# A hybrid decoder layer on eight cores: 64-row score products in two banks, a 64x64 last inverse level, and another first stage

## The edit

- Scores: KK[:, 0] holds all 128 rows of hi, KK[:, 1] of lo, Q2 likewise. A step `sc` now makes both maps of a key group: three products (hi hi, lo hi, hi lo) of 64 rows for each map, rows 0 to 63 and 64 to 127 in turn, map 0 into a PJ bank and map 1 into a TB bank. The row maximum of both maps is taken at once. Evictions of `dk` and `dq` become one ScalarE and one VectorE instruction.
- Last inverse level: y multiplies A[64:128, 0:64] by U's upper right quarter, z2 T[0:64, 0:64] by the result; copies of 64x256, and a plain copy in place of the masked one.
- First stage: the transposes of x go round four banks (TB and ZB), freed by halves. The norm row and ident are waited for alone; six constants follow behind x tile 1; eleven behind tile 12; keys and diag behind tile 15.
- Tables: `sc` at 4 places 0.81 apart instead of 8 places 1.0 apart; ba's lag 1.91 instead of 1.613; ba 2 is moved by 1.21, xb 5 by -1.67 instead of -3.072; other lags and offsets change a little.

```diff
-STARTS = (0, 85.42, 157.503, 232.486)
-CHAINS = ((60.997, 119.86), (46.231, 107.844), (45.778, 108.927), (44.251, 96))
-SCORES = (68.476, 55.563, 55.834, 55.078)
-LAG = {"x_load": 0.652, "x_norm": 0.669, "x_step": 2.47, "ba": 1.613, "gates": 1.666, "w_load": 0.33, "w": 2.2, "tap":
-       0.612, "tap_step": 0.4, "silu": 2.5, "gb": -2.004, "gbm": 0.345, "gram": 1.33, "grama": 0.816, "gdump": 2.076,
-       "gread": 4.814, "tv": 3.161, "sub": 4.203, "tput": 15.417, "tget": 21.423, "oq": 2.471, "e2": 1.443, "gq":
-       4.809, "expand": 2.459, "ofin": 3.398, "sc": 1.0, "map": 4.133, "ex": 4.465, "pr": 9.981, "prg": 11.623,
-       "prg_step": 0.64, "pt": 14.3, "pt_step": 0.643, "pv": 17.802, "pvf": 19.524, "wol": -10.194, "oin": 0.438, "on":
-       1.106, "ota": 1.182, "oa": 5.98, "oa_step": 3.013, "obn": 1.151, "w_low": 0.93, "wo": -5.521, "wo_step": 2.015}
-SHIFT = {"tensor": {"s2": 0.152, "pv": -0.322},
-         "scalar": {"xq": 1.21, "prg": -1.27, "xb": -0.337, "tk": 0.09, "e2": 0.522},
-         "vector": {"convb": 0.175},
+STARTS = (0, 85.42, 157.52, 232.49)
+CHAINS = ((60.95, 119.86), (47.4, 107.84), (45.78, 109.14), (44.25, 96))
+SCORES = (68.48, 55.56, 55.81, 55.08)
+LAG = {"x_load": 0.65, "x_norm": 0.82, "x_step": 2.47, "ba": 1.91, "gates": 1.67, "w_load": 0.33, "w": 2.2, "tap":
+       0.61, "tap_step": 0.4, "silu": 2.5, "gb": -2.16, "gbm": 0.5, "gram": 1.33, "grama": 0.82, "gdump": 0.97,
+       "gread": 4.75, "tv": 4.73, "sub": 5.09, "tput": 15.42, "tget": 21.42, "oq": 2.47, "e2": 1.44, "gq": 4.81,
+       "expand": 2.46, "ofin": 3.4, "sc": 0.81, "map": 4.13, "ex": 4.46, "pr": 9.98, "prg": 11.62, "prg_step": 0.64,
+       "pt": 14.2, "pt_step": 0.64, "pv": 17.8, "pvf": 19.52, "wol": -10.19, "oin": 0.46, "on": 1.11, "ota": 0.82,
+       "oa": 5.98, "oa_step": 3.01, "obn": 1.15, "w_low": 0.92, "wo": -5.52, "wo_step": 2.02}
+SHIFT = {"tensor": {"s2": 0.15, "pv": -0.32},
+         "scalar": {"xq": 1.21, "prg": -1.27, "xb": -0.34, "e2": 0.52},
+         "vector": {"convb": 0.17},
          "gpsimd": {"sub": 6.54},
          "sync": {}}
 
 
...
@@ -209,9 +209,9 @@
 
         for t in range(OT):
             base = at + SCORES[h] + t * (LAG["pv"] + 0.2)
+            for b in range(NG):
+                add(base + LAG["sc"] * b, "sc", h, t, b)
             for m in range(2):
-                for b in range(NG):
-                    add(base + LAG["map"] * m + LAG["sc"] * b, "sc", h, t, m, b)
                 add(base + LAG["map"] * m + LAG["ex"], "ex", h, t, m)
             add(base + LAG["pr"], "pr", h, t)
...
-TURN_UNITS = {}
-for _step in SCHEDULE:
-    if _step[0] == "xb":
-        for _half in range(2):
-            TURN_UNITS["xb", _step[1], _half] = len(TURN_UNITS)
-    elif _step[0] in ("gates", "tv", "tk", "oq", "pt", "ota", "otb"):
-        TURN_UNITS[_step] = len(TURN_UNITS)
-TURN_KEYS = list(TURN_UNITS)
+TURN_BANKS = [[], [], [], []]
+
+
+def place_turned():
+
+    other = 0
+    for step in SCHEDULE:
+        if step[0] == "xb":
+            for half in range(2):
+                TURN_BANKS[(2 * step[1] + half) % 4].append(("xb", step[1], half))
+        elif step[0] in ("gates", "tv", "tk", "oq", "pt", "ota", "otb", "sc"):
+            TURN_BANKS[other].append((*step[:3], 1, step[3]) if step[0] == "sc" else step)
+            other = 1 - other
+
+
+place_turned()
...
             if key[0] in ("ota", "otb"):
@@ -576,7 +590,7 @@
 
         def score_count(h, t, m, b):
 
-            return 5 * (2 * (OT * h + t) + m) + b + 1 + (b == NG - 1)
...
 
         def pj_bank(key):
             b, n = PJ_PLACES[key]
...
-            return TB[n % 2], turned[n % 2], n // 2 + 1
+            b, n = TURN_PLACES[key]
+            return (TB[b] if b < 2 else ZB[b - 2]), turned[b], n + 1
 
         def turn_wait(pe, key):
 
-            n = TURN_UNITS[key]
-            if n >= 2:
-                pe.wait_ge(*turn_freed(TURN_KEYS[n - 2]))
+            b, n = TURN_PLACES[key]
+            if n:
+                pe.wait_ge(*turn_freed(TURN_BANKS[b][n - 1]))
 
         def sq_wait(pe, key):
...
@@ -634,13 +648,14 @@
         @block.sync
         def _(sp):
             sp.dma_start(xs[:, 0, :], x_d[0:P, :]).then_inc(x_in[0], 16)
-            for dst, src in ((ident[:], c_ident), (nwrow, norm_w.to_broadcast([P, D])), (wba, wba_d),
-                             (alog, a_log.to_broadcast([P, H])), (dtb, dt_bias.to_broadcast([P, H])),
-                             (headc[:], c_head), (cw[:], conv_d), (tri[:], c_tri)):
-                sp.dma_start(dst, src).then_inc(const_in, 16)
+            for dst, src in ((nwrow, norm_w.to_broadcast([P, D])), (ident[:], c_ident)):
+                sp.dma_start(dst, src).then_inc(pre_in, 16)
+            const = [(wba, wba_d), (alog, a_log.to_broadcast([P, H])), (dtb, dt_bias.to_broadcast([P, H])),
+                     (headc[:], c_head), (cw[:], conv_d), (tri[:], c_tri)]
+            assert len(const) == CONST
 
             late = [(after[:], c_after), (upto[:], c_upto), (block_[:], c_block), (id16[:], c_id16),
-                    (level_f, c_level), (diag[:], c_diag), (keys[:], c_keys),
+                    (level_f, c_level),
...
@@ -654,9 +669,15 @@
 
                     wait(sp, x_n, i - 3)
                     sp.dma_start(xs[:, i % 4, :], x_d[i * P:(i + 1) * P, :]).then_inc(x_in[i % 4], 16)
-                    if i == 5:
+                    if i == 1:
+                        for dst, src in const:
+                            sp.dma_start(dst, src).then_inc(const_in, 16)
+                    if i == NT - 4:
                         for dst, src in late:
                             sp.dma_start(dst, src).then_inc(late_in, 16)
+                    if i == NT - 1:
+                        for dst, src in ((keys[:], c_keys), (diag[:], c_diag)):
+                            sp.dma_start(dst, src).then_inc(keys_in, 16)
                 elif kind == "wl":
...
-                                       start=True, stop=True)
+                        if v < LEVELS - 1:
+                            mm = pe.matmul(SQ[:, c * P:(c + 1) * P], A[:, GC * g + c, :], TU[:, g % 2, 1, c, :],
+                                           start=True, stop=True)
+                        else:
+
+                            mm = pe.matmul(SQ[0:64, c * 64:(c + 1) * 64], A[64:P, GC * g + c, 0:64],
+                                           TU[64:P, g % 2, 1, c, 64:P], start=True, stop=True)
                     mm.then_inc(sq_mm, 1)
                 elif kind == "z2":
                     h, g, v = a
@@ -933,7 +959,8 @@
...
                             mm.then_inc(z_mm, 1)
                     else:
                         for c in range(GC):
-                            mm = pe.matmul(ZB[0][:, c * P:(c + 1) * P], T_[:, c, :], Ys[:, c, :], start=True, stop=True)
+                            mm = pe.matmul(ZB[0][0:64, c * 64:(c + 1) * 64], T_[0:64, c, 0:64],
+                                           Y2[:, c * 64:(c + 1) * 64], start=True, stop=True)
                         mm.then_inc(z_mm, 1)
                 elif kind == "s1":
                     h, i = a
...
                         pe.matmul(OO, AQ[:, c, :], vn[:], start=True, stop=True).then_inc(o2_mm, 1)
                 elif kind == "sc":
-                    h, t, m, b = a
-                    key = (kind, *a)
+                    h, t, b = a
                     first, n = key_groups(t)[b]
 
-                    pe.wait_ge(kq_lo, 2 * (max(kq_unit(("dk", h, b)), kq_unit(("dq", h, 0))) + 1))
-                    pj_wait(pe, key)
-                    dst, done, _ = pj_bank(key)
-                    for q, start in ((QA, True), (QB, False)):
-                        mm = pe.matmul(dst[:, 0:n * P], q[:, m, t * P:(t + 1) * P], KK[:, m, first * P:(first + n) * P],
-                                       start=start, stop=not start)
-                    mm.then_inc(done, 1)
+                    pe.wait_ge(kq_lo, max(kq_unit(("dk", h, b)), kq_unit(("dq", h, 0))) + 1)
+                    pj_wait(pe, (kind, h, t, 0, b))
+                    turn_wait(pe, (kind, h, t, 1, b))
+                    banks = (pj_bank((kind, h, t, 0, b)), turn_bank((kind, h, t, 1, b)))
+                    for p, (q_part, k_part) in enumerate(((0, 0), (1, 0), (0, 1))):
+                        for m in range(2):
+                            rows = slice(64 * m, 64 * m + 64)
...
@@ -1066,6 +1094,9 @@
                         act.wait_ge(done, n)
                         a_(xTh[:, 4 * half:4 * half + 4, i * P:(i + 1) * P],
                            src[:].rearrange("p (k n) -> p k n", k=4)).then_inc(x_hi, 1)
+                    if i == 0:
+                        act.wait_ge(const_in, 16 * CONST)
+                        a_(wbah, wba, scale=W_SCALE).then_inc(ba_hi, 1)
                 elif kind == "w":
...
                     key = (kind, h, b)
-                    n = kq_unit(key)
                     src, done, value = pj_bank(key)
                     act.wait_ge(done, value)
 
```

(70 more changed lines are left out.)

69 lines of the change are left out of this document (42 added, 27 removed).

## What the kernel has to compute

```python
def hybrid_layer(x, ...):                 # L 2048 tokens, D 1024, 4 + 4 heads of 128
    h = rmsnorm(x, norm_w)
    proj = h @ w_in                       # gq gk gv gz gb ga | dq dk dvv dz
    # group A: gated DeltaNet
    gq, gk, gv = split(silu(causal_depthwise_conv(concat(gq, gk, gv), conv_w)))
    # l2norm of gq, gk; beta = sigmoid(gb); g = -exp(a_log) * softplus(ga + dt_bias)
    # per chunk: m = strict(k_beta k^T * decay); t_inv = (I + m)^-1; u = t_inv v_beta; ...
    # chunk after chunk: v_new = u - w S; o = q_dec S + a_qk v_new; S = S * exp(g_last) + k_dec^T v_new
    # group B: differential attention, q and k split 2 x 64, causal, with a distance penalty
    s = einsum("bqhcd,bkhcd->bhcqk", q, k) * scale + bias      # two maps c a head
    p = softmax(s); p = p[c=0] - lam * p[c=1]; o_b = p @ v
    return x + concat(norm(o_a) * silu(gz), norm(o_b) * silu(dz)) @ w_out
# and a last rmsnorm
```

## Baseline

| | |
|---|---|
| median of 3 runs | 845.41 us (844.82 to 846.81) |
| profiled execution | 845.97 us, its slowest core's span 844.2 us |
| spans of the 8 cores | 829.5 to 844.2 us, mean granted clock 0.964 to 0.975 |
| busy on core 3 | TensorE 731.5, weight loads 543.4, VectorE 524.2, ScalarE 346.8, GpSimd 228.7 us |

### Profiler output for the unedited kernel

The page is one execution under the profiler, slowest core; times in us unless marked ns, Lnnn a source line. Parts: engine busy times, 40 slices in busy tenths (PEclk is TensorE's granted clock), DMA queues, the critical chain, the costliest instruction groups (busy, mean ns, idle before and its releaser), DMA issues.

```text
span 844.2 us, 16236 instructions; the slowest of 8 cores (829.5 to 844.2 us)
## 1 busy us (share of the span) xinstructions
PE 731.5 (87%) x6093; PEld 543.4 (64%) x6093; DVE 524.2 (62%) x1209; ACT 346.8 (41%) x766; POOL 228.7 (27%) x472
## 2 busy tenths in 40 slices
PE   2769868987799998999989889999899889986785
PEld 1546635676666655899656548896675469985642
DVE  3566773667588567455885675666875554556715
ACT  4355343345446333344463333353633332444411
POOL 1121134361121456201211754111216361102011
PEclk9989979999899999999999999999999999999699
DMA  6552011222110131121101031210100211023101
GB/s 183 167 210 76 1 65 30 76 77 69 39 51 7 31 71 64 39 57 40 30 27 31 26 84 57 60 32 17 52 25 26 70 58 33 2 79 122 62 26 50
DMA packets 46076, 49.05 MB, mean 58 GB/s; under 512 B 28912, under 2 KB 33712, under 8 KB 45872
## 3 DMA queue, kind: packets, MB, share of 16 engines
q1 hardware_dynamic: 46000, 48.02, 19.2%
HBM read 40.90 MB, written 7.11 MB: 57 GB/s over the span
## 4 chain that ended last, share of the span: by engine, by line
PE 61%; DVE 18%; ACT 8%; DMA 6%; issue 5%; POOL 1%; SPq 0%; ACTq 0%; POOLq 0%; DVEq 0%
PE bank L791 31%; PE bank L913 4%; PE bank L1042 3%; PE bank L1011 3%; PE bank L929 3%; PE bank L931 3%; PE bank L987 2%; DVE Cv L1425 2%; DMA SC<-in_x 2%; PE bank L869 2%; DVE Ck L1425 2%; PE bank L950 2%; DMA wst<-in_w_out 2%; DVE W L1302 1%; PE bank L936 1%
## 5 line engine op out<-in xcount | busy, mean ns | idle before, releaser
L791 PE MATMUL bank<-xTh,W 128*128 128x512 f16 (+2 forms) x896 | 280.5, 370 | 1.7 <-DVE sm L1579 1.3
L791 PE MATMUL bank<-xTl,W 128*128 128x512 f16 (+2 forms) x448 | 165.8, 370 | 0.0
L791 PEld LDWEIGHTS bank<-xTh,W 128*128 128x128 f16 x896 | 89.1, 99 | 81.9 <-issue 8.6
L791 PE MATMUL bank<-W,xTh 128*128 128x128 f16 x1280 | 116.4, 221 | 2.5 <-DVE W L1302 1.3
L791 PE MATMUL bank<-W,xTl 128*128 128x128 f16 x640 | 112.3, 221 | 0.0
L791 PEld LDWEIGHTS bank<-W,xTh 128*128 128x128 f16 x1280 | 102.1, 99 | 7.2 <-issue 2.2
L1746 POOL TENSOR_TENSOR TU<-TC,block 128x512 f32<-128x512 f32 x32 | 45.2, 1438 | 111.9 <-PE bank L963 101.4
L791 PEld LDWEIGHTS bank<-xTl,W 128*128 128x128 f16 x448 | 44.5, 99 | 32.9 <-issue 2.5
L791 PEld LDWEIGHTS bank<-W,xTl 128*128 128x128 f16 x640 | 63.2, 99 | 0.0
L1514 DVE COPY_PREDICATED TU<-level,bank 128x512 f32<-128x512 uint8 x64 | 45.2, 728 | 25.0 <-PE bank L931 24.6
L913 PE MATMUL bank<-TU,A 128*128 128x128 f32 x384 | 54.5, 287 | 3.2 <-DVE A L1495 1.4
(11 more groups left out here) (211 smaller groups left out, 1471.4 us busy)
## 6 DMA issues: line engine op xcount, KB each, us to landing
wst<-in_w SPq DMA_DIRECT2D x32, 512.0 KB, 3.4
SC<-in_x SPq DMA_DIRECT2D x16, 512.0 KB, 4.9
A<-g_scr SPq DMA_DIRECT2D x16, 256.0 KB, 3.8
a_scr<-A SPq DMA_DIRECT2D x16, 256.0 KB, 2.0
wst<-in_w_out SPq DMA_DIRECT2D x8, 512.0 KB, 3.3
keys<-in_c_keys SPq DMA_DIRECT2D x1, 1024.0 KB, 8.4
A<-a_scr SPq DMA_DIRECT2D x64, 8.0 KB
TC<-t_scr SPq DMA_DIRECT2D x16, 64.0 KB, 3.8
```

The costliest lines, as they stand in the source:

```text
L791: mm = pe.matmul(dst, lhs, rhs, start=start, stop=stop)
```

## On the chip

The kernel now needs 2.9% less time.

The changed kernel takes 820.45 us (median; 818.46 to 822.07) beside 845.12 us for the kernel before on the same chip: a ratio of 0.9707, 95% interval 0.9678 to 0.9736. That is 24.7 us or 2.9% faster, where 820 us were forecast from 845.41. The sum was right, but several of its terms were not: gains that were counted too large made up for some that were counted as nothing, and that they did so this closely is luck. The profiled execution has a span of 820.3 us on its slowest core, core 5.

A forecast was written before the change was run, and what follows sets the result against it. Bounds: loads and the engine-to-engine chain at the start, TensorE in the long middle. Start 12.4 + middle 13.3 + tail 1.5 - 2.0 = 25.2 us off 845.97, 820.8, so 820 us against the median; range 809 to 830.

The forecast's parts named there:

- What bounds the kernel: From 120 to 745 us TensorE is the bound; 92% of what it is relieved of should come off the time.
- The start, first term: At the start ScalarE needs only x tile 0, not the constants; first transpose at 9.2 us, 4.9 us gained.
- Four banks: At the start, four transpose banks and the new order bring the first projection piece to 24.7 us, 4.3 us gained.
- Late constants: At the start, late loads moved behind tile 12 no longer delay x tile 6: 3.2 us gained.
- Last inverse level: In the middle, 128 products halve on both sides, 0.111 us saved on each: 14.2 us gained.
- Scores: In the middle, pairs of 64-row products run at once: 6.7 us gained, against 6.4 us for 128 mode changes.
- TensorE hardly waits for those banks: nothing: Key and query evictions, fewer instructions on ScalarE and VectorE: counted as no gain.
- I charge 2 us: In the score steps, a pair needs two banks and waits for VectorE's reductions: 2 us lost.
- Rival 4: In the scores, VectorE's reductions hold the next pair's bank, 1.45 us at 24 steps: 853 us, chance 0.07.
- Tail: At the end, the last group's two last-level products run at the lower clock when halved: 1.5 us gained.
- Rivals 1 and 2: Score pairs run in turn, 839 us, chance 0.14; every mode change empties the array, 833.5 us, chance 0.12.
- Rival 3: The start is bound by loads, only 4.9 of its 12.4 us are won: 827.5 us, chance 0.11.

The follow-up runs named there:

- the row-half run: Changed kernel with all six products of a score block taking rows 0 to 63, map 0 computed twice, map 1 left out: ratio 0.9877, 835.49 us.

## Afterwards

### Why the prediction was right, and where it was wrong

- **What bounds the kernel**: right. The middle is TensorE's; but "92% of what it is relieved of" counts busy time only. The idle time there (51 us from the gates to the last projection) was taken as a fixed share, and more than half of the middle's gain, 8.5 us, came out of it.
- **The start, first term (4.9 us)**: right in size, by two misses that cancel in part: tile 0 landed at 4.3 to 5.4 us and not at 5.6, but the table load of 1.28 us stood behind it. "Before square and root are done" holds on four cores; on the other four the scaling waited for ident, on the slowest until 9.57 us. The first transposes, forecast for 9.2 us, came at 9.8 (median). "That is just hidden" failed for ba: x tile 1, not the constants, was late, and ba waited 4.28 us.
- **Four banks (4.3 us)**: failed as counted. The banks give 0. The order, which the same term held, gives 2.0 us at the gates. The first piece came at 30.27 us on the slowest core and not at 24.7: 1.8 us since the first transposes were late there (11.00), 2.8 since the second tile was (6.67 us behind, for 3.88), and 1.0 more from tile 2 to the piece than counted.
- **Late constants (3.2 us)**: right, 3.7 us.
- **Last inverse level (14.2 us less its changes)**: right in kind, too large. Net of 0.05 us a change and times 0.92 it was 10.1 us; 7.1 us of busy time came off in the profile, and the runs show 3 us. The weight side does halve (0.61 us for 0.95 a group, where 0.50 was expected).
- **Scores (6.7 us less their changes)**: the pairs run at once, as taken; but at the measured price of a change they give some 0.5 us of the 3.2 that were left. The mis-sized term is the change of mode, 6.4 us for 128; at 0.09 to 0.10 us it is some 12 us.
- **"TensorE hardly waits for those banks: nothing"**, of the evictions of keys and queries: this step failed. Halving the keys' is worth 9.1 us in the new order (5.4 of them idle time), and together with the pairs 2.7 us in the old one. TensorE does not wait for those banks; it waits for a copy that stands behind the evictions on ScalarE. And the order counted as nothing in the middle. These two, some 8 us of 15.3 together (the idle time), stood in for what the terms of the last level and of the scores lacked. So the middle's sum came out by errors that cancel, which is luck.
- **"I charge 2 us" for reductions**: TensorE waits for a score's bank 0.8 us in all. Rival 4 did not occur.
- **Tail (+1.5 us)**: failed. 3.0 us were lost up to the last inverse product, 2.4 of them idle time. The single staging buffer holds this stretch (5.5 us came off with two); why its eight blocks take 2 us longer than before is not shown.
- Rivals 1 and 2: the first refuted by the row-half run, the second by gaps of 0.09 to 0.10 in place of 0.165 us. Rival 3's cause (loads of x) is real for the second tile, which starts 2.8 us late (6.67 us after the first in place of 3.88), but the 12.0 us of the start were won all the same.

### What to carry to other kernels

Halved products gain when both sides of a product halve and blocks are long: count two mode changes for every block, and take its cost from the distance of starts, not from a record's duration. Relief of an engine that isn't the bound counts as soon as a queue of it holds something that the bound waits for, and how much it counts depends on the order: undo changes singly and in pairs before adding up what they are worth. A single staging buffer in the tail is a chain of its own; look at its period first. When an engine's first instruction moves, see what moves with it: here a table load that was hidden came onto the path.

### What the runs showed of the hardware that I had not expected

- 64-row products in different row halves each run in their own stream, free of the program's order between them: map 1's first started 0.010 us after map 0's, though issued three products later.
- A float32 product of 64 rows with 128 weight columns is slower than one of full size: 1.04 against 0.95 us for eight records (0.119 against 0.112 us from record to record), while 64 weight columns give 0.065 us. So the 1.04 us are the weight columns' doing, not the rows'.
- A change of mode costs 0.085 to 0.10 us in each direction, about the same for float16 scores and float32 quarters.
- On ScalarE an eviction of 64 partitions takes as long as one of 128: 1.18 us for two of 64x512, 0.57 us for one of 128x512.
